# Block pairs of seven products in the Fourier phase of a hybrid mixer step on one Trainium2 core

## The chip, the core and the metric

The kernel runs on one core of a Trainium2 chip. The metric is the device time of one execution in microseconds (us). Five engines work side by side and meet only through semaphores: TensorE (PE in the rows, its weight loads PEld), VectorE (DVE), ScalarE (ACT), GpSimd (POOL) and SyncE (SP), which issues most DMAs. Each engine works through its own list of instructions in order; an instruction that waits holds up all behind it on that engine.

## The reference

Two layers of a mixer act on 640 tokens: 512 latent tokens of a 64-wide grid and 128 context tokens. In each layer a normalised, modulated input h (640 x 1024) feeds four branches; each is gated, projected to 1024 channels, weighted by a sigmoid merge gate and summed:

```python
(sg_u, sg_v, sg_gate, dq, dk, dv, d_gate, nq, nk, nv, n_gate, f_gate, merge) = jnp.split(h @ w_in, IN_SPLITS, axis=-1)
...
y_f = fourier_mix(h)   # real part of the orthonormal 2-D DFT over (positions, 256 channels), 4 channel groups
g = jax.nn.sigmoid(merge.reshape(b, s, N_BRANCH, D_MODEL))
mixed = (g[..., 0, :] * ((y_sg * jax.nn.silu(sg_gate)) @ p_sg)
         + g[..., 1, :] * ((y_diff * jax.nn.silu(d_gate)) @ p_diff)
         + g[..., 2, :] * ((y_na * jax.nn.silu(n_gate)) @ p_na)
         + g[..., 3, :] * ((y_f * jax.nn.silu(f_gate)) @ p_fnet))
out = rms_norm(mixed @ w_o, g_post)
return x + gate * out, new_ctx
```

The last two branches of this sum, the neighbourhood attention's (index 2) and the Fourier branch's (index 3), are what the text below calls M2/P2 and M3/P3; the products h @ w_in for f_gate are the steps F.

## The kernel before

Everything is computed in float32 with split operands: a number is kept as a rounded high part and the rest, and a product is three matmuls (high x high, high x low, low x high). h lies in SBUF with channels on partitions as `hT[:, part, k, token]`, part 0 high and 1 low, eight k of 128 channels. A second buffer of that shape, `act`, holds the branch outputs; the two change roles in the next layer.

The program is one list of steps, made by `plan()`; `layer_middle()` lists those of a layer. Every engine runs the same list and does its own part of each step, so the list is the order of each engine's queue. A step F or M multiplies 128 columns of w_in with h: 8 k x 3 terms x 2 halves of 320 tokens = 48 matmuls of 128x128x320. A step P multiplies a branch output with 128 columns of its projection (24 matmuls in branches 0 to 2, where two P steps share one weight slot, 48 in branch 3). F, M, P, FB and some others write to one of two pairs of PSUM banks in turn; a step's first matmul waits until the last use of its pair has been read (semaphores free0, free1). ScalarE makes the tanh of an M step; VectorE evicts a P step with two instructions (the gated product, then the addition to `mixed`).

Weights come as a stream of 512 KB tiles (1024 columns) through two raw buffers. For each, ScalarE copies the high part (`whi`) and VectorE subtracts it to get the low part (`wlo`, here called a split). There are five slots for the pair of them (SPLITS). ScalarE makes a slot's high part at the step where the slot four places ahead (AHEAD) is first used and the slot five places ahead has been used last, whichever is later; VectorE's split stands two steps behind (BEHIND), at the head of that step's part on VectorE. The first matmul that uses a slot waits for its split.

A fence precedes the Fourier phase: ScalarE and VectorE wait there for everything before. Then ScalarE loads the table of sines and cosines (LFN). The phase, by steps: branch(2), that is M 2,0, M 2,1, P 2,0, P 2,1 and so on, with DG and GR (a row of gates spread by matmuls) and the four FD among them; FA; four groups of F, F, FB; branch(3). FD (VectorE) adds high and low of two k of h and folds them into even and odd parts over channels and positions. FA multiplies the folds with the channel tables, 24 matmuls for the four groups; FB multiplies FA's result of one group with the position tables, two results U and V. ScalarE copies V to `Vs`; VectorE makes `less` = U - Vs and `more` = U + Vs, and from them, with the gate of step F, the branch's output z for two k (three pieces each, plus two one-row copies); ScalarE and VectorE split z into high and low parts. At the end MX turns `mixed` into the operand of the output projection (steps T wo0 and T wo1).

```python
last = branch(2)
...
for g in range(GROUPS):
    last.insert(4 + 4 * g, ("FD", g))
last.append(("FA",))
for g in range(GROUPS):
    last += [("F", "fgate", 2 * g), ("F", "fgate", 2 * g + 1), ("FB", g)]
last += branch(3)
```

Lines that the rows name: L1705 is the matmul of F, M and P, L1145 the split, L1536 the gated product of a P step, L1470 to L1480 FD, L1856 to L1888 FA and FB, L994 the copy to Vs, L1503 less and more, L1509 the row copy, L1474 an addition of FD, L1300 a rotary addition of the attention stage (its shape is of use), L766 and L771 GpSimd's split and power, L1186 and L1234 additions of VectorE with two SBUF inputs.

Of the kernel before, what the change touches and what calls it, by code (L numbers as in the profile page):

```python
# [12 lines left out]
P = 128  # L23
# [3 lines left out]
DEC = 512  # L27
# [15 lines left out]
for _name, _width in (("mix_o", 256), ("mix_e", P + 1), ("cos", 2 * NYQ), ("sin", 2 * NYQ), ("cosp", P), ("sinp", P),  # L43
# [122 lines left out]
PARTS = 4  # L166
DEFERRED = DEPTH * MODS - 2 * KT
# [106 lines left out]
def layer_middle(l):  # L274
# [43 lines left out]
    s += [("MX", k) for k in range(6, KT)] + [("FENCE",), ("LEND",)]
    return s + T("wo0")
# [55 lines left out]
def variant(step):  # L375
# [30 lines left out]
OPERAND = [("SG", 3), ("YT", "diff", 3), ("YN", 3), ("FB", GROUPS - 1)]  # L406
USES_D = {"F", "VT", "SG", "M", "P", "YT", "FB", "GR"}
# [7 lines left out]
class Plan:  # L415


    def __init__(self):
# [7 lines left out]
        slot = d = 0  # L426
        self.first_of_slot, self.last_of_slot = {}, {}
        chunk = {}
        for i, (l, step) in enumerate(self.seq):
            s = step[1] if step[0] == "PART" else step  # L430
            if s[0] in ("T", "TK", "FA"):
                since = 0

            if s[0] == "FG":
                self.buf[i] = self.buf[self.at[l, ("F", "dgate", s[1])]]
            end = self.at[l, s]
            self.cuts[end] = self.cuts.get(end, 0) + 1
            if self.cuts[end] == 1:
# [25 lines left out]
        for n in range(slot):  # L464
# [8 lines left out]
            self.issue.setdefault(max(i, floor), []).append(n)  # L473
# [6 lines left out]
        self.stream, self.entry = [], {}  # L480
        waiting = [(sum(first < i for first in self.first_of_slot.values()) + LEAD, ("D", s[1]))
                   for i, s in enumerate(self.steps) if s[0] == "DM"]
        for n in range(slot):
            while waiting and waiting[0][0] <= n:
                self.stream.append(waiting.pop(0)[1])
            self.stream.append(("W", n))
# [3 lines left out]
        for i, made in self.issue.items():  # L490
            for n in made:
                assert all(self.at[0, ("DM", d - ASIDE)] <= i for kind, d in self.stream[:self.entry["W", n]] if kind == "D" and d >= ASIDE)
# [1567 lines left out]
```

## Time and profile before

| | |
|---|---|
| time, median of 3 runs | 1973.95 us (1973.67 to 1979.42) |
| span of the profiled execution | 1970.2 us |
| TensorE busy | 1898.9 us, 96% |
| VectorE busy | 1058.3 us, 54% |
| ScalarE busy | 679.4 us, 34% |
| GpSimd busy | 54.0 us, 3% |
| Fourier phase of layer 0 | 658.7 to 940.4 us |
| Fourier phase of layer 1 | 1623.4 to 1905.1 us |

The profile is that of one execution; the span runs from its first to its last instruction. Matmuls are pipelined, so the time of one is read from the distance of starts, not from its duration. In the rows a bracket at the end gives how long the engine had been idle and what released it.

### The profile page before, as it was taken

What the parts mean: (1) busy time and instruction counts of PE and PEld (TensorE: products, weight loads), DVE (VectorE), ACT (ScalarE), POOL (GpSimd) and SP (SyncE); (2) the same over time, 40 slices, a digit from 0 to 9 for tenths busy, and PEclk for the clock granted to TensorE, in tenths of its full rate; (3) what the DMA queues carried; (4) which work ended last, traced back from release to release, by engine and by line L of the source; (5) the groups of instructions that cost most, each with busy time, mean ns of one, the idle gap of its engine ahead of it and who ended that gap; (6) DMA issues with size and microseconds to landing.
All of it is one profiled execution on the core that took longest, in us unless ns stands there. A gap on an engine that the chain in (4) does not pass through costs nothing.

```text
span 1970.2 us, 31247 instructions
## 1 busy us (share of the span) xinstructions
PE 1898.9 (96%) x12568; PEld 1763.4 (90%) x12568; DVE 1058.3 (54%) x1721; ACT 679.4 (34%) x1295; POOL 54.0 (3%) x63
## 2 busy tenths in 40 slices
PE   7899999999999999999979999999999999999997
PEld 4798888889999999999869889889999999999996
DVE  2588787644555554533454355666445546545243
ACT  5423355424433221323243234544334332222221
POOL 2300000000000000000010000000000000000000
PEclk9999999999999999999989999999999999999999
DMA  7453421122211221122322222111212112112241
GB/s 307 161 176 130 171 86 44 51 90 68 72 55 65 87 74 33 64 76 86 139 100 83 81 86 75 44 44 55 92 59 76 58 61 96 65 44 65 75 142 61
DMA packets 51103, 172.18 MB, mean 87 GB/s; under 512 B 6800, under 2 KB 7440, under 8 KB 50960
## 3 DMA queue, kind: packets, MB, share of 16 engines
q1 hardware_dynamic: 41024, 146.60, 21.3%
q10 hardware_dynamic: 9936, 23.59, 3.4%
q8 instruction: 100, 1.64, 0.3%
q14 instruction: 43, 0.35, 0.1%
HBM read 162.82 MB, written 7.34 MB: 86 GB/s over the span
## 4 chain that ended last, share of the span: by engine, by line
PE 44%; DVE 4%; ACT 1%; issue 1%; POOL 0%; DMA 0%; ACTq 0%; DVEq 0%; POOLq 0%
PE ps L1705 30%; PE ps L1578 3%; PE ps L1579 3%; PE ps L1580 3%; PE ps L1812 1%; PE ps L1831 1%; PE ps L1821 1%; DVE wlo L1145 1%; PE ps L1786 1%; PE ps L1771 1%; POOL stats L771 0%; DVE X L1560 0%; ACT Pm L1035 0%; ACT whi L824 0%; PE ps L1856 0%
## 5 line engine op out<-in xcount | busy, mean ns | idle before, releaser
L1705 PE MATMUL ps<-bufA,whi 128*128 128x320 f32 x2816 | 539.9, 314 | 14.8 <-DVE vn L1250 4.1
L1705 PE MATMUL ps<-bufB,whi 128*128 128x320 f32 x2816 | 537.2, 313 | 7.4 <-ACT gate_m L1070 3.8
L1705 PEld LDWEIGHTS ps<-bufA,whi 128*128 128x128 f32 x2816 | 441.8, 189 | 24.7 <-issue 18.6
L1705 PEld LDWEIGHTS ps<-bufB,whi 128*128 128x128 f32 x2816 | 439.2, 188 | 17.1 <-issue 11.0
L824 ACT ACTIVATE whi<-raw 128x1024 fp32r<-128x1024 f32 x224 | 237.5, 1060 | 338.6 <-DMA raw<-in_wstream 240.5
L1145 DVE TENSOR_TENSOR wlo<-raw,whi 128x1024 fp32r<-128x1024 f32 x216 | 264.7, 1225 | 128.8 <-ACT whi L824 111.5
L1705 PE MATMUL ps<-bufA,wlo 128*128 128x320 f32 x1408 | 322.6, 310 | 0.0
L1705 PE MATMUL ps<-bufB,wlo 128*128 128x320 f32 x1408 | 321.2, 309 | 0.0
L1705 PEld LDWEIGHTS ps<-bufA,wlo 128*128 128x128 f32 x1408 | 236.8, 189 | 0.0
L1705 PEld LDWEIGHTS ps<-bufB,wlo 128*128 128x128 f32 x1408 | 235.4, 188 | 0.0
L1536 DVE SCALAR_TENSOR_TENSOR z<-gate_m,ps 128x640 f32<-128x640 f32 x48 | 39.4, 821 | 178.1 <-PE ps L1705 177.4
L1070 ACT ACTIVATE gate_m<-ps 128x640 f32<-128x640 f32 x64 | 45.2, 706 | 160.7 <-PE ps L1705 148.8
L1578 PE MATMUL ps<-whi,bufA 128*128 128x512 f32 x240 | 96.4, 402 | 2.5 <-DVE z L1331 1.4
L1578 PE MATMUL ps<-whi,bufB 128*128 128x512 f32 x240 | 94.9, 395 | 0.2 <-DVE wlo L1145 0.2
L1580 PE MATMUL ps<-whi,bufA 128*128 128x512 f32 x240 | 94.4, 393 | 0.0
L1579 PE MATMUL ps<-wlo,bufA 128*128 128x512 f32 x240 | 94.2, 393 | 0.0
L1580 PE MATMUL ps<-whi,bufB 128*128 128x512 f32 x240 | 93.7, 391 | 0.0
L1579 PE MATMUL ps<-wlo,bufB 128*128 128x512 f32 x240 | 93.7, 390 | 0.0
L771 POOL TENSOR_TENSOR stats<-stats,neghalf 128x1 f32<-128x1 f32 (+1 forms) x38 | 32.3, 851 | 1851.3 <-DVE stats L1216 1182.7
L1124 DVE CUSTOM_DVE_ANT_0 mixed<-stage,mixed 128x1024 f32<-128x1024 f32 x64 | 78.4, 1225 | 2.8 <-DVE bufB L1132 0.6
L1025 ACT ACTIVATE Pm<-ps,nmax 128x384 f32<-128x384 f32 (+1 forms) x80 | 43.1, 539 | 64.0 <-DVE nmax L1370 63.7
L1054 ACT ACTIVATE AT<-ps 128x384 f32<-128x384 f32 (+1 forms) x80 | 35.9, 449 | 71.4 <-PE ps L1812 69.6
(228 smaller groups left out, 1962.1 us busy)
## 6 DMA issues: line engine op xcount, KB each, us to landing
raw<-in_wstream SPq DMA_DIRECT2D x224, 512.0 KB, 3.2
stage<-in_wstream SPq DMA_DIRECT2D x32, 512.0 KB, 4.6
stage<-in_w_mod SPq DMA_DIRECT2D x16, 512.0 KB, 12.7
out_y_sample<-X ACTq DMA_DIRECT2D x8, 512.0 KB, 2.6
Pm<-in_rpb ACTq DMA_DIRECT2D x12, 256.0 KB, 3.1
X<-in_x_sample SPq DMA_DIRECT2D x4, 512.0 KB, 5.3
xres<-in_x_sample ACTq DMA_DIRECT2D x4, 512.0 KB, 5.7
xres<-out_y_sample ACTq DMA_DIRECT2D x4, 512.0 KB, 5.7
```

The source lines that it names most:

```text
L771: pool.tensor_tensor(out, src, neghalf[:, 0:out.shape[-1]], ALU.pow).then_inc(sems["powd"], 1)
L824: act_e.activation(whi[:, s % SPLITS, :], raw[:, s % RAWS, :], ACT.Copy).then_inc(sems["hi"], 1)
L1025: act_e.activation(dst, src, ACT.Exp, bias=nmax[:, slot:slot + 1], accum_out=esum[:, slot:slot + 1]).then_inc(sems["expd"], 1)
L1054: act_e.activation(turned_sb[:, u % 2, 0:n], ps[:, 6 + u % 2, 0:n], ACT.Copy).then_inc(sems["atready"], 1)
L1070: act_e.activation(halves(gate_m[:, m % 2, :]), dsplit(b), ACT.Tanh, scale=0.5).then_inc(sems[f"free{b}"], 1)
L1124: yield dve.tensor_tensor_reduce(dots_out, src, rows[:, c, :], 0.5, 0.0, ALU.mult, ALU.add, mods[:, l, 2 * m + c:2 * m + c + 1])
L1145: dve.tensor_tensor(wlo[:, n % SPLITS, :], raw[:, n % RAWS, :], whi[:, n % SPLITS, :].bitcast(F32), ALU.subtract).then_inc(sems["lo"], 1)
L1536: dve.scalar_tensor_tensor(halves(dst), halves(gate_m[:, m % 2, :]), 1.0, dsplit(b), ALU.add, ALU.mult).then_inc(sems[f"free{b}"], 1)
L1578: pe.matmul(out, stat_hi, mov_hi, start=first, stop=False)
L1579: pe.matmul(out, stat_hi, mov_lo, start=False, stop=False)
L1580: return pe.matmul(out, stat_lo, mov_hi, start=False, stop=last)
L1705: ins = pe.matmul(ps[:, 2 * b + n, 0:HALF], wt[:, cols], src[:, part, base + k, n * HALF:(n + 1) * HALF], start=k == 0 and wt is hi and pa ...
```

## The change

The products of F, of M3 and of the second half of M2 (M2,4 to M2,7) are done two steps at a time. Weights (256 columns x 1024 channels) and h (1024 channels x 640 tokens) are cut in two along each axis, and the 2x2 block product is made of seven products of half size instead of eight (Strassen's scheme in Winograd's form). A step ("X", tag, m, p) is product p of the pair m, m+1: 4 k x 3 terms = 12 matmuls of 128x128x320, so 84 for a pair instead of 96.

Sums of h blocks: a step TB on GpSimd (eight additions of 1280 elements), then four steps TH, in which ScalarE and VectorE split the results. Sums of weight blocks: a step SS on VectorE for each pair (four additions of 512), behind product 2 of the pair ahead. The pair's tiles no longer go through the raw buffers; SP loads them into `pairs`, and a pair takes four weight slots (three of 1024 columns, one of 512) where it took two. The products go to banks 4 to 7; two of the seven are accumulated there, the other sums are made by VectorE (five additions of 320 elements, "uadd"). Gates of F are made from quarters: four tanh and four gate instructions of 320 for a pair.

The order changes: all FD come early, FA is cut into one step for each group, and FB's work on VectorE is cut into FB, FZ (two halves) and FY, which run between the products of the next pair. DG and GR move to the end of the layer. Nyquist row products become the steps FN and FL. The diff, cut to its core:

```diff
+    pair = lambda kind, m: [("X", kind, m, p) for p in range(PRODUCTS)]
+    s += [("M", 2, 0), ("FD", 0), ("TB",), ("M", 2, 1), ("FD", 1), ("P", 2, 0), ("P", 2, 1), ("FD", 2), ("M", 2, 2), ("FD", 3), ("M", 2, 3)]
+    s += [("P", 2, 2), ("TH", 0), ("TH", 1), ("TH", 2), ("P", 2, 3), ("TH", 3)] + [("FA", g) for g in range(GROUPS)]
+    s += pair("M2", 4) + [("FN",), ("P", 2, 4), ("P", 2, 5)]
+    s += pair("M2", 6) + [("FL",), ("P", 2, 6), ("P", 2, 7)]
+    def behind(steps, g):
+        return steps if g < 0 else steps[:2] + [("FZ", g, 0), steps[2], ("FZ", g, 1), steps[3], ("FY", g)] + steps[4:]
     for g in range(GROUPS):
+        s += behind(pair("F", 2 * g), g - 1) + [("FB", g)]
+    for m in range(0, KT - 2, 2):
+        s += behind(pair("M3", m), GROUPS - 1 if m == 0 else -1) + [("P", 3, m), ("P", 3, m + 1)]
+    s += pair("M3", KT - 2) + [("DG", 0)] + [("MX", k) for k in range(3)] + [("P", 3, KT - 2), ("GR", 0), ("DG", 1)]
+    s += [("MX", k) for k in range(3, 6)] + [("P", 3, KT - 1), ("GR", 1)]
...
+        at = s.index(("FD", 2) if ahead is None else ("X", *ahead, 2)) + 1
+        s.insert(at, ("SS", tag, m))
...
+UNIT = ((0, 0), (1, 1), (0, 1), (2, 0), (2, 1), (3, 0), (1, 0))
+                at = self.base[first] + UNIT[s[3]][0]
+                self.unit_of[i] = (at, UNIT[s[3]][1])
...
+                elif kind == "TB":
+                    for out, a, b, op in (
+                            (("T3", 1), ("B12", 0), ("B12", 1), ALU.add),
...
+                        pool.tensor_tensor(f32(*out), f32(*a), f32(*b), op).then_inc(sems["tsum"], 1)
+                        pool.wait_ge(sems["tsum"], count.own("tsum"))
...
+                    elif kind == "SS":
+                        dve.wait_ge(sems["pair0"], 16 * (n + 1))
+                        dve.wait_ge(sems["pair1"], 16 * (n + 1))
+                        if n:
+                            dve.wait_ge(sems["lo"], PLAN.first_slot(n - 1) + PAIR_SLOTS)
+                        a11, a12, a21, a22, s2, s1, s3, s4 = (pairs[:, u, :] for u in range(8))
+                        for out, a, b, op in ((s1, a21, a22, ALU.add), (s2, s1, a11, ALU.subtract),
+                                              (s3, a11, a21, ALU.subtract), (s4, a12, s2, ALU.subtract)):
+                            dve.tensor_tensor(out, a, b, op).then_inc(sems["sw"], 1)
...
+                    elif kind == "X":
+                        if p == 1:
+                            add(usum[:, 0, :], 5, usum[:, 0, :])
+                        elif p == 3:
+                            add(usum[:, 1, :], 6, usum[:, 0, :])
+                        elif p == 4:
+                            add(gate_m[:, 1, HALF:NTOK], 7, usum[:, 1, :])
+                        elif p == 5:
+                            add(gate_m[:, 0, HALF:NTOK], 5, usum[:, 1, :])
+                        elif p == 6:
+                            add(gate_m[:, 1, 0:HALF], 7, usum[:, 0, :])
+                        if tag == "F" and p in (3, 5, 6):
+                            gate_of((3, 5, 6).index(p))
...
+                    elif kind == "X":
+                        if p == 0 and (tag, m) == ("M2", 4):
...
+                            pe.wait_ge(sems["tlo"], count.before("tlo"))
+                        elif p == 0:
+                            pe.wait_ge(sems["gtanh"], count.before("gtanh"))
+                            if count.before("gated"):
+                                pe.wait_ge(sems["gated"], count.before("gated"))
+                        elif p in (1, 4):
+                            pe.wait_ge(sems["uadd"], 5 * at)
+                        elif p == 2:
+                            pe.wait_ge(sems["xcopy"], count.step("xcopy", first))
+                        elif p == 3 and at:
+                            pe.wait_ge(sems["uadd"], 5 * at - 3)
+                        elif p in (5, 6):
+                            pe.wait_ge(sems["uadd"], 5 * at + (1 if p == 5 else 3))
+                        out = ps[:, (4, 5, 4, 6, 7, 5, 7)[p], 0:HALF]
```

In the steps FB, FZ and FY VectorE does the work that FB held before: in FB the last gate, less and more; in FZ,0 the first z, two row copies and its low part; in FZ,1 the second z; in FY its low part. FA now copies 768 columns for each group on VectorE, into the bank pairs that the P steps use in turn.

## Rows read from the trace of the kernel before

**Rows 1.** The page's first part: busy time, share of span, instructions.
```profile
PE 1898.9 (96%) x12568; PEld 1763.4 (90%) x12568; DVE 1058.3 (54%) x1721; ACT 679.4 (34%) x1295; POOL 54.0 (3%) x63
```

**Rows 2.** Busy time by stretch: both Fourier phases, FA, and one F group.
```profile
core 0: us, PE busy (x) PEld busy (x) DVE busy (x) ACT busy (x) POOL busy (x), PEclk, DMA share, GB/s
748.80:757.30 8.50, 8.50 (x54) 7.51 (x52) 5.84 (x7) 1.06 (x1) 0.00 (x0) 1.00 0.36 125
810.50:827.70 17.20, 17.20 (x113) 16.37 (x112) 10.39 (x17) 5.50 (x7) 0.00 (x0) 1.00 0.18 62
658.70:940.40 281.70, 279.93 (x1903) 273.85 (x1902) 133.51 (x179) 71.58 (x83) 0.00 (x0) 1.00 0.21 72
1623.40:1905.10 281.70, 279.93 (x1903) 273.85 (x1901) 133.49 (x179) 71.56 (x83) 0.00 (x0) 1.00 0.21 71
```

**Rows 3.** Timeline of TensorE: start, duration, operation; an F group, an M pair.
```profile
810.63 0.84 PE L1705 MATMUL ps<-bufA,whi 128*128 128x320 f32 x4
...
824.80 1.03 PE L1882 MATMUL ps<-tabs,AB 128*128 128x257 f32 x4
...
827.72 0.83 PE L1705 MATMUL ps<-bufA,whi 128*128 128x320 f32 x4
...
855.96 0.75 PE L1705 MATMUL ps<-bufA,whi 128*128 128x320 f32 x4
...
870.03 0.75 PE L1705 MATMUL ps<-bufB,whi 128*128 128x320 f32 x4
```

**Rows 4.** VectorE's groups by form: shape, count | busy us, mean ns | idle before.
```profile
L1145 DVE TENSOR_TENSOR wlo<-raw,whi 128x1024 fp32r<-128x1024 f32 x216 | 264.7, 1225 | 128.8 <-ACT whi L824 111.5 <-DMA xres<-out_y_sample 4.4 <-DMA xres<-in_x_sample 4.4
...
L1474 DVE TENSOR_TENSOR EO<-z,AB 128x640 f32<-128x640 f32 x16 | 13.2, 825 | 0.5
...
L1300 DVE TENSOR_TENSOR qr<-rt 128x512 f32<-128x512 f32 x16 | 11.1, 692 | 0.6
...
L1503 DVE TENSOR_TENSOR diag<-ps,Vs 128x385 f32<-128x385 f32 x16 | 9.0, 560 | 7.2 <-ACT Vs L994 6.9
...
L1509 DVE COPY diag<-ps 1x385 f32<-1x385 f32 x8 | 4.4, 554 | 0.3
```

**Rows 5.** Timeline behind FB's end at 810.63: the copy to Vs, less and more.
```profile
810.96 0.49 ACT L994 ACTIVATE Vs<-ps 128x385 f32<-128x385 f32 x1 [1.85 <-PE ps L1888]
...
811.55 1.16 DVE L1503 TENSOR_TENSOR diag<-ps,Vs 128x385 f32<-128x385 f32 x2 [0.27 <-ACT Vs L994]
```

**Rows 6.** Opening of the phase: timeline rows, and the tables' DMA (KB, us to landing).
```profile
658.72 0.83 PE L1705 MATMUL ps<-bufA,whi 128*128 128x320 f32 x4
...
666.36 0.35 ACTq L828 DMA_DIRECT2D tabs<-in_dft  x1
...
676.69 0.82 DVE L1536 SCALAR_TENSOR_TENSOR z<-gate_m,ps 128x640 f32<-128x640 f32 x1 [6.09 <-PE ps L1705]
...
tabs<-in_dft ACTq DMA_DIRECT2D x2, 965.5 KB, 4.7
```

**Rows 7.** Timeline where GpSimd and VectorE meet, at 19 and at 992 us.
```profile
19.07 2.37 POOL L766 TENSOR_TENSOR wlo<-raw,whi 128x1024 fp32r<-128x1024 f32 x1 [2.43 <-ACT whi L824]
...
19.44 2.01 DVE L1186 TENSOR_TENSOR amul<-amul,gpre 128x4 f32<-128x4 f32 x1
...
992.68 1.22 DVE L1234 TENSOR_TENSOR bufB<-hz,bufB 128x1024 fp32r<-128x1024 f32 x1
...
992.79 1.52 POOL L771 TENSOR_TENSOR stats<-stats,neghalf 128x1 f32<-128x1 f32 x1 [3.91 <-DVE stats L1216]
```

**Rows 8.** TensorE behind an idle: timeline, then the stretch with its granted clock.
```profile
281.87 0.49 PE L1791 MATMUL ps<-cK,QT 64*128 64x128 f32 x4 [1.79 <-DVE yb L1396]
282.29 1.21 PE L1705 MATMUL ps<-bufA,whi 128*128 128x320 f32 x4
...
286.58 0.75 PE L1705 MATMUL ps<-bufA,whi 128*128 128x320 f32 x4
...
284.00:286.00 2.00, 2.00 (x10) 2.00 (x9) 1.90 (x4) 0.00 (x0) 0.00 (x0) 0.50 0.00 0
```

More of the change, by code:

```diff
@@ L485, in __init__ @@
                 self.stream.append(waiting.pop(0)[1])
-            self.stream.append(("W", n))
+            if n in self.raw_of:
+                self.stream.append(("W", n))
+            elif n in bases:
+                self.stream += [("Q", (bases[n], half)) for half in range(2)]
         assert not waiting
@@ L669, in program, with piece, mixed_rows, quarter @@
         XST, VST, YST = 1, 2, 3
-        both = diag[:].rearrange("p k c -> p (k c)")
-        less, more = both[:, 0:FOLDED], both[:, 512:512 + FOLDED]
+        more = Vs
+        lines = tabs[:, TABS["mix_o"].start:TABS["mix_o"].start + FOLDED]
+        def piece(layer, g):
+            return plains[1 - layer % 2][:, g % 2, 4 + 2 * (g // 2):6 + 2 * (g // 2), :]
+        def mixed_rows(layer, g):
+            return piece(layer, g).rearrange("p a t -> p (a t)")[:, 0:3 * 257].rearrange("p (j c) -> p j c", j=3)
+        def quarter(hT, name, part, k=slice(0, KT // 2)):
+            if name in ("T2", "T3", "T4"):
+                return combos[:, int(name[1]) - 2, part, k, :]
+            ks = slice(k.start + KT // 2, k.stop + KT // 2) if name in ("B21", "B22") else k
+            return hT[:, part, ks, 0:HALF] if name in ("B11", "B21") else hT[:, part, ks, HALF:NTOK]
+        def unit_source(n):
+            key = next(key for key, base in PLAN.base.items() if base <= n < base + PAIR_SLOTS)
+            at = 2 * (n - PLAN.base[key])
+            at = {0: 0, 2: 3, 4: 5, 6: 7}[at]
+            return PLAN.pair[key], pairs[:, at:at + (1 if at == 7 else 2), :].rearrange("p a c -> p (a c)")
         def tab(name, rows=P):
@@ L1889, in _ @@
+                        ins = pe.matmul(out[:, NYQ:FOLDED], AB[:, 2, 0:P], tab("sinp"), start=True, stop=True)
                         ins.then_inc(sems["dready"], 1)
@@ L1984, in weight_stream @@
             out[e] = across[:, 2 * KT + n]
-    def feature(a, c):
-        return rows(a[:, c:c + P]).transpose(1, 0, 2)
-    for s, i in PLAN.first_of_slot.items():
+        elif kind == "Q":
+            (l, _, tag, m), half = n
+            at = W_IN_AT["fgate"] if tag == "F" else W_IN_AT["merge"] + int(tag[1]) * D_MODEL
+            out[e] = feature(w_in[l], at + P * (m + half)).reshape(P, SLOT)
+    for s in PLAN.whole:
+        i = PLAN.first_of_slot[s]
         l, step = PLAN.seq[i]
```

436 lines of the change are left out of this document (311 added, 125 removed).

## Prediction

> **What bounds the kernel now.** I read the busy times first: TensorE is busy for 96% of the span [rows 1]. Then the stage: the stretch that the change rewrites lasts 281.7 us in each layer, and in it TensorE is busy for 279.9, VectorE for 133.5, ScalarE for 71.6 and GpSimd not at all [rows 2]. Then the pace of TensorE inside it: the 96 matmuls of a pair of merge steps take 870.03 - 855.96 = 14.07 us, 0.1466 us each, and the next step's first matmul follows the last without a gap [rows 3]. So a matmul taken out is worth 0.147 us as long as nothing else becomes late. A group of the Fourier branch (two F steps, then FB) takes 827.72 - 810.63 = 17.09 us, of it 2.92 for FB [rows 3]; VectorE has 10.4 us to do in such a group [rows 2]. Whether the gain arrives hangs on whether VectorE can still follow, so most of what comes is a walk along its queue.
>
> **What the change takes from TensorE.** Ten pairs per layer (2 of M2, 4 of F, 4 of M3) go from 96 to 84 matmuls: a pair is 12.32 us where it was 14.07, 1.76 less; 20 pairs give 35.2 us. A product (12 matmuls) lasts 1.76. FA, FN, FL and FB issue about the same matmuls as before, in another order; I count them as even (0.2 us gained). DG and GR move to the layer's end, where TensorE has P 3,6 and P 3,7 to cover VectorE's eight small instructions: even.
>
> **What it puts on VectorE.** Durations by form [rows 4]: 1024 elements 1.225 us, 640 0.825, 512 0.692, 385 0.560, the one-row copy 0.554; between 385 and 640 that is 1.04 ns per element on 0.16, so 320 elements are 0.49, 768 0.96, 1280 1.49. Dependent instructions follow each other by 0.035 more. In one F group VectorE then has: four splits (three of 1024, one of 512) 4.51; SS, four of 512, 2.92; five sums of 320, 2.65; four gates of 320, 2.12; less and more 1.19; FZ, six pieces, 2.52; two row copies 1.18; two low parts of z 1.72. Together 18.8 us, against 12.32 + 2.92 = 15.24 for TensorE. VectorE becomes the bound of the F groups, and 18.8 is already above the 17.09 of before.
>
> **One F group, walked.** T is the start of product 0. VectorE gets Vs at T+0.9 (as before: ScalarE starts 0.33 after FB's end, VectorE 0.59 later [rows 5]). Its queue from there, in the order of the steps and with a split ahead of the step two after its issue: less, more (T+2.1), splits of slots 2 and 3 (4.1), sum 1 (4.6), split of the next pair's slot 0 (5.9), z of FZ half 0 (7.1), row copies (8.3), its low part (9.2), SS (12.1), z of half 1 (13.4), split of the next pair's slot 1 (14.6), sum 3 and a gate (15.7), FY (16.5), sum 4 (17.1). TensorE has done products 0 to 5 by T+10.6, but product 6 accumulates into bank 7 and waits for sum 4: it starts at T+17.2 and ends at 18.9, FB at 21.8. Then the next group. VectorE's last gate, which the next product 0 also waits for, is done at 20.9, ahead of that. So 21.8 instead of 17.09, with TensorE idle for 6.6 us in the middle.
>
> That idle has a price of its own. After an idle of 1.79 us, TensorE's granted clock was 0.50 (1.2 GHz), and 18 matmuls from 282.29 to 286.58 took 4.29 us instead of 18 x 0.1466 = 2.64 [rows 8]: 1.65 us. With product 6 and FB behind the idle this is on the path: 23.5 us per group, 6.4 more than before. Three groups (g = 1 to 3) have that form: 19.3 us per layer. The pair M3,0 carries FZ of group 3 but no gates: sum 4 comes at 16.5, product 6 ends at 18.4, with the clock 20.0 instead of 14.07: 5.9.
>
> **The pairs with cover.** F,0 has no FZ: sum 4 at T+11.5, product 6 late by 0.9, a gain of 0.9 left of 1.76. M2,4 and M2,6 are late by 0.4 at product 6: 1.4 gained each. M3,2 and M3,4: product 1 waits for the split of its slot 1, which stands on VectorE behind the eviction of the P step that has just ended (0.3 + 1.72 + 1.26 = T+3.3 instead of 1.76), and product 6 by 0.4: 0.3 lost each; M3,6 even. Sum of these 3.1 gained.
>
> **The opening of the phase.** Before, the eviction of P 2,0 runs at 676.69, ahead of the first FD [rows 6], and no matmul waits. Now FD 0 and FD 1 stand ahead of it, and FD 0 waits for the tables: issued at 666.36, 4.7 us to land [rows 6], so 671.1. An FD is 4.6 us. M2,0 starts at 658.72 [rows 6]; with 7.04 us for an M step (48 matmuls) and 3.52 for a P step of M2 (24), M2,2 needs the bank of P 2,0 at 679.9.
>
> At the same time GpSimd runs TB, eight instructions of 1280 elements with both inputs in SBUF. The nearest row is 2.37 us for 1024 [rows 7]; 2.95 each, 24.4 with gaps. What they do to VectorE is in the same rows: an addition of 4 elements with two SBUF inputs took 2.01 us and ended at 21.45, when GpSimd's 2.37 from 19.07 was over (21.44); and at 992.79 GpSimd's one-element instruction took 1.52 us, ending 0.41 after VectorE's 1.22 from 992.68 [rows 7]. So each side held the other for a whole instruction. No row shows two long chains against each other, so I bound it: nothing (they overlap), or TB's rest behind 671.1, about 18 to 20 us, in series with VectorE. I take the series, as the rows show complete exclusion. Every large instruction of FD has two SBUF inputs: FD 0 ends near 666.4 + 24.4 + 4.6 - 1 = 694.4.
>
> The Trainium skill, page "SBUF — State Buffer", section "Who interferes with whom", states for this pair of engines an exclusive lock for the whole instruction, given by order of issue. By it, the two chains would take turns; [rows 7] agree as far as single instructions go, and no run here shows the turns. If VectorE went first each time instead, the sum would hardly change, since TH needs TB's results and M2,4 needs TH.
>
> From 694.4: split 1.26, FD 1 4.6, split 1.26, eviction 0.86: 702.4. TensorE idles from 679.9 to 702.5, then 1.65 for the clock: M2,2, M2,3, P 2,2, P 2,3 end at 725.2. VectorE behind 702.4: rest of the P evictions 2.6, split and FD 2 5.9, SS 2.9, FD 3 and a split 5.9 (719.7); eviction of P 2,2 from 722.0 to 723.7; four TH of 1.53 with two splits and the eviction of P 2,3 between: 733.6. FA 1 waits for that eviction (731.2), FA 2 and FA 3 for VectorE's copies of FA 0 and FA 1 (behind TH): M2,4 starts near 739 where it could, with 8.5 for FA as before [rows 2], at 700.9 + 8.5 = 709.4. Cost 30 us per layer. Without the exclusion, FD 0 ends at 676 and the same walk gives M2,2 late by 4 to 5, M2,4 by about 12.
>
> **Sum per layer:** +30 (opening) + 19.3 (F groups 1 to 3) + 5.9 (M3,0) - 3.1 (pairs with cover) - 0.2 = 51.9 us; both layers have the same durations before [rows 2], so 104 us. The profiled execution: 1970.2 + 104 = 2074; the median of the runs, 1973.95, stands 3.75 above that span, so **2078 us**.
>
> **Rivals.** (1) The forecast: VectorE binds, and TB holds it. 0.62; its own range is 2055 to 2105. (2) TB runs beside VectorE: only the opening changes, 12 instead of 30; 1973.95 + 2 x 34 = 2042. For it: the exclusion was seen with tiny instructions on one side. Against it: three more instances like the first at 29.62, 40.45 and 51.28, all complete. 0.15. (3) Faster: TensorE takes its 12 matmuls less per pair and nothing is late, 1973.95 - 35.2 = 1939. It decides at one place, sum 4 against product 6: VectorE's queue ahead of it would have to fit in 10.6 us where I count 17.1, and P 2,0 would have to be evicted by 679.9. For it: VectorE is idle for half of the stage today [rows 2]. Against it: the 18.8 us of a group are counted from rows, not estimated. 0.05. (4) Near even: VectorE binds in the F groups at its bare 18.8, the clock stays up, and the opening costs little: 4 x 1.7 lost against 10 gained per layer, with 5 to 10 for the opening: 1965 to 1985. 0.05. (5) Worse: tables and first pairs (1 MB more at the same moment) land late, GpSimd's strided instructions take more than 2.95, the clock falls more often: each 3 us at the opening and 2 us per group more, 2105 to 2135. 0.13. That the change does not do what it says: TensorE's instructions would then stay at 12568; by the code they fall by 240 and rise by a dozen. I give it nothing.
>
> **Chances.** A measurement tells about 0.3% from no change, 6 us. Slower by more: cases 1, 2, 5 and a part of 4: 0.91. Faster by more: case 3 and a little of 4: 0.06. Within: 0.03. The range takes case 1, case 2 from 2038 and the lower part of case 5: 2038 to 2110.
>
> **What would show it.** Right: TensorE's instructions near 12340, VectorE's share well up; in each F group one TensorE idle of 5 to 7 us ahead of product 6, released by VectorE's sum 4, and half clock behind it; an idle of about 20 us ahead of M2,2, released by VectorE; FD's additions two to four times longer in the profile while GpSimd runs TB. Wrong if F groups stay under 17 us, if M2,2 starts at 680, or if TB and FD keep their own durations side by side (then 2042).

## The result, and the profile after

The changed kernel takes 2092.0 us (median of four runs, 2090.3 to 2093.1) where the kernel before takes 1975.7 on the same chip: a ratio of 1.059, 95% interval 1.057 to 1.060. The profiled execution has a span of 2088.3 us, 118.1 more than before. The page's first line (busy time, share of the span, instructions; [rows 1] is the one of before):

```profile
PE 1897.4 (91%) x12352; PEld 1753.4 (84%) x12352; DVE 1250.9 (60%) x1987; ACT 744.6 (36%) x1411; POOL 105.0 (5%) x79
```

TensorE has 216 instructions less and is busy for the same time, because part of them run at half clock (a granted clock of 0.91 and 0.92 over the two phases, below, where it was 1.00 [rows 2]); it is idle for 120 us more. VectorE has 193 us more to do. The busy time by stretch (columns as in [rows 2]): one F group, then both Fourier phases.

```profile
804.56:827.92 23.36, 17.39 (x101) 16.23 (x100) 17.33 (x29) 8.22 (x13) 0.00 (x0) 0.85 0.14 46
662.12:1002.70 340.58, 280.69 (x1796) 269.99 (x1794) 230.69 (x314) 102.59 (x139) 25.54 (x8) 0.91 0.17 59
1685.42:2022.80 337.38, 278.00 (x1795) 267.46 (x1794) 231.59 (x314) 102.60 (x139) 25.56 (x8) 0.92 0.17 60
```

The phases take 340.6 and 337.4 us instead of 281.7: 58.9 + 55.7 = 114.6 of the 118.1. The other 3.4 us lie ahead of the first phase, which starts at 662.12 instead of 658.72. In the ten other kernels below the code ahead of that point is the same and it starts anywhere from 658.67 to 661.72, so all but 0.4 of this is the spread of that stretch, which the change leaves as it was.

What TensorE waited for, over the whole span (line, what ended the wait: us, times, longest):

```profile
PE ps L2109 <- DVE gate_m L1692: 51.7, 13, 6.0
PE ps L1938 <- DVE z L1765: 46.1, 4, 21.4
...
PE ps L2109 <- DVE wlo L1312: 8.8, 6, 1.5
PE ps L2120 <- DVE z L1765: 7.6, 2, 3.8
...
PE ps L2109 <- ACT usum L1140: 4.5, 2, 2.3
```

L2109 are the products of the pairs, L1938 the plain F, M and P steps, L2120 FA. The first row is product 6 waiting for the addition of product 4. The second is M2,2 waiting for the eviction of P 2,0 (21.4 and 21.3 in the two layers), and P 3,7 for that of P 3,6 (1.9 and 1.5).

**An F group.** TensorE, timeline around product 6 of F,2 (start, duration, operation, idle time before and what ended it):

```profile
815.05 0.31 PE L2109 MATMUL ps<-bufA,wlo 128*128 128x320 f32 x1
821.33 0.90 PE L2109 MATMUL ps<-combos,whi 128*128 128x320 f32 x2 [5.97 <-DVE gate_m L1692]
...
824.70 1.33 PE L2151 MATMUL ps<-tabs,plainB 128*128 128x257 f32 x4
```

VectorE in the same group:

```profile
813.47 2.87 DVE L1685 TENSOR_TENSOR pairs<-pairs 128x512 f32<-128x512 f32 x4
816.37 0.43 DVE L1734 SCALAR_TENSOR_TENSOR z<-Vs,gate_m 128x257 f32<-128x257 f32 x1
...
817.62 1.22 DVE L1312 TENSOR_TENSOR wlo<-pairs,whi 128x1024 fp32r<-128x1024 f32 x1
818.88 0.49 DVE L1692 TENSOR_TENSOR usum<-ps,usum 128x320 f32<-128x320 f32 x1
819.40 0.49 DVE L1700 SCALAR_TENSOR_TENSOR gate_m<-tmp,ps 128x320 f32<-128x320 f32 x1
819.93 0.83 DVE L1751 TENSOR_TENSOR bufB<-z,bufB 128x640 fp32r<-128x640 f32 x1
820.79 1.02 DVE L1692 TENSOR_TENSOR gate_m<-ps,usum 128x320 f32<-128x320 f32 x2
```

VectorE runs from 805.49 to 822.4 with hardly a gap. Product 4 was ready at 813.4, but its addition is the first of the two at 820.79, behind the weight sums, the second half of FZ, a split, the addition of product 3, a gate and FY. Product 6, 12 matmuls, then takes 3.37 us instead of 1.76, at half clock.

**The opening.** GpSimd's additions (TB):

```profile
670.85 6.01 POOL L906 TENSOR_TENSOR sums<-bufA 128x1280 f32<-128x1280 f32 x2 [264.13 <-issue]
676.94 3.43 POOL L906 TENSOR_TENSOR sums<-sums 128x1280 f32<-128x1280 f32 x1
680.45 3.41 POOL L906 TENSOR_TENSOR sums<-bufA 128x1280 f32<-128x1280 f32 x1
...
694.00 2.94 POOL L906 TENSOR_TENSOR sums<-sums 128x1280 f32<-128x1280 f32 x1
```

VectorE beside it, FD 0, and FD 1 behind it:

```profile
675.25 2.30 DVE L1638 TENSOR_TENSOR z<-bufA 128x640 f32<-128x640 f32 x1 [5.09 <-DMA tabs<-in_dft]
677.58 3.48 DVE L1638 TENSOR_TENSOR usum<-bufA 128x640 f32<-128x640 f32 x1
681.09 6.88 DVE L1642 TENSOR_TENSOR plainB<-z,usum 128x640 f32<-128x640 f32 x2
688.00 2.73 DVE L1645 COPY EOn<-plainB 128x2 f32<-128x2 f32 x1
...
694.24 3.78 DVE L1312 TENSOR_TENSOR wlo<-raw,whi 128x1024 fp32r<-128x1024 f32 x1
698.05 0.82 DVE L1638 TENSOR_TENSOR z<-bufA 128x640 f32<-128x640 f32 x1
```

The two engines take turns: an addition of 0.82 us takes 3.48 while GpSimd's stands in the way, a copy of two columns 2.73 instead of 0.17. Behind GpSimd's end at 696.94 the same operations are back at 0.82. So the eviction of P 2,0, done at 676.69 before [rows 6], comes at 703.93, and M2,2 starts at 704.90, 42.8 us after M2,0.

### The profile page after: what moved, and what is told of

The parts are those of the page before. It is cut to its first block, busy times and chain, and to the rows that moved or that the text cites. A ratio compares the mean times of both kernels' runs of the same rounds, so it can differ in the third digit from the quotient of the medians.

```text
span 2088.3 us, 31702 instructions
## 1 busy us (share of the span) xinstructions
PE 1897.4 (91%) x12352; PEld 1753.4 (84%) x12352; DVE 1250.9 (60%) x1987; ACT 744.6 (36%) x1411; POOL 105.0 (5%) x79
## 4 chain that ended last, share of the span: by engine, by line
PE 36%; DVE 10%; ACT 2%; issue 1%; DMA 1%; POOL 0%; ACTq 0%; DVEq 0%; SPq 0%; POOLq 0%
PE ps L1938 21%; PE ps L1809 3%; PE ps L1811 3%; PE ps L1810 3%; DVE wlo L1312 3%; PE ps L2109 2%; DVE pairs L1685 1%; PE ps L2045 1%; PE ps L2064 1%; PE ps L2054 1%; DMA pairs<-in_wstream 1%; PE ps L2019 1%; PE ps L2004 0%; ACT whi L945 0%; DVE plainA L1642 0%
## 5 line engine op out<-in xcount | busy, mean ns | idle before, releaser
L1938 PE MATMUL ps<-bufA,whi 128*128 128x320 f32 x2176 | 424.2, 317 | 36.4 <-DVE z L1765 22.9
L1938 PE MATMUL ps<-bufB,whi 128*128 128x320 f32 x2176 | 419.2, 315 | 28.9 <-DVE z L1765 23.2
L1938 PEld LDWEIGHTS ps<-bufA,whi 128*128 128x128 f32 x2176 | 345.3, 192 | 47.0 <-DVE wlo L1312 23.3
L1938 PEld LDWEIGHTS ps<-bufB,whi 128*128 128x128 f32 x2176 | 340.9, 189 | 39.0 <-DVE wlo L1312 23.2
L1938 PE MATMUL ps<-bufA,wlo 128*128 128x320 f32 x1088 | 251.1, 312 | 0.0
L1938 PE MATMUL ps<-bufB,wlo 128*128 128x320 f32 x1088 | 249.0, 310 | 0.0
L1938 PEld LDWEIGHTS ps<-bufA,wlo 128*128 128x128 f32 x1088 | 185.2, 191 | 0.0
L1938 PEld LDWEIGHTS ps<-bufB,wlo 128*128 128x128 f32 x1088 | 182.9, 189 | 0.0
L2109 PE MATMUL ps<-combos,whi 128*128 128x320 f32 x480 | 118.6, 336 | 61.0 <-DVE gate_m L1692 51.7
L2109 PEld LDWEIGHTS ps<-combos,whi 128*128 128x128 f32 x480 | 87.4, 206 | 66.9 <-DVE gate_m L1692 56.7
L945 ACT ACTIVATE whi<-pairs 128x1024 fp32r<-128x1024 f32 x80 | 76.4, 954 | 120.8 <-DVE pairs L1685 86.3
L1312 DVE TENSOR_TENSOR wlo<-pairs,whi 128x1024 fp32r<-128x1024 f32 x80 | 87.4, 1092 | 2.7
## 6 DMA issues: line engine op xcount, KB each, us to landing
stage<-in_w_mod SPq DMA_DIRECT2D x16, 512.0 KB, 12.7
```

The costliest lines, as they stand in the source:

```text
L945: act_e.activation(whi[:, s % SPLITS, 0:w], src, ACT.Copy).then_inc(sems["hi"], 1)
L1312: dve.tensor_tensor(wlo[:, n % SPLITS, 0:w], src, whi[:, n % SPLITS, 0:w].bitcast(F32), ALU.subtract).then_inc(sems["lo"], 1)
L1938: ins = pe.matmul(ps[:, 2 * b + n, 0:HALF], wt[:, cols], src[:, part, base + k, n * HALF:(n + 1) * HALF], start=k == 0 and wt is hi and pa ...
L2109: ins = pe.matmul(out, wt[:, slot % SPLITS, cols], quarter(hT, name, part, slice(k, k + 1)).rearrange("p a t -> p (a t)"), start=k == 0 an ...
```

## The experiments

Theory from the prediction: VectorE's queue sets the time, at the opening because GpSimd's additions hold it, in the F groups because the weight sums and FZ stand ahead of the addition that product 6 waits for. Rivals: the order alone makes the opening late, or VectorE's whole work, not its order, bounds the groups. Beside the runs stand the numbers of layer 0.

**GpSimd's additions cut to 8 columns.**

```diff
-                        pool.tensor_tensor(f32(*out), f32(*a), f32(*b), op).then_inc(sems["tsum"], 1)
+                        few = lambda x: quarter(hT, "B11", 0)[:, 0:1, 0:8].bitcast(F32)
+                        pool.tensor_tensor(sums[:, 0, 0, 0:1, 0:8], few(a), few(b), op).then_inc(sems["tsum"], 1)
...
-                        src = sums[:, 0, 0] if name == "B12" else sums[:, int(name[1]) - 2, 1]
+                        src = quarter(hT, "B11", 0).bitcast(F32)
...
```

> GpSimd's eight additions are cut from 1280 columns to 8, in their place and with their signals; what they should make is left out, and the split of the combinations reads a block of the operand instead. Theory (VectorE waits out every GpSimd addition, so FD 0 takes some 22 us instead of 4.6): FD 0's operations go back to 0.82, 0.83, 1.69, 0.17, 0.42 and 0.48 us; FD 0, FD 1 and two splits end near 687, so that M2,2 starts 25 to 28 us after M2,0 instead of 42.8, M2,4's product 0 some 61 to 66 after it instead of 80.7, and the whole takes 2092 - 2 x (15 to 20) = 2052 to 2062 us. Rival (the order alone costs: two FDs stand ahead of the evictions of P 2,0 and P 2,1, whatever GpSimd does): M2,2 still starts over 38 us after M2,0, and the time stays above 2084.

Measured 2056.2 us. VectorE at FD 0:

```profile
673.17 0.83 DVE L1639 TENSOR_TENSOR z<-bufA 128x640 f32<-128x640 f32 x1 [5.10 <-DMA tabs<-in_dft]
674.03 0.82 DVE L1639 TENSOR_TENSOR usum<-bufA 128x640 f32<-128x640 f32 x1
674.88 1.68 DVE L1643 TENSOR_TENSOR plainB<-z,usum 128x640 f32<-128x640 f32 x2
676.60 0.17 DVE L1646 COPY EOn<-plainB 128x2 f32<-128x2 f32 x1
```

M2,2 starts 25.9 us after M2,0, M2,4 63.4 after it. So of the opening's 30 us per layer, 17.3 are GpSimd's hold on VectorE. The other 12.7 stay. 8.3 of them are two waits of TensorE for evictions that stand in VectorE's queue (4.5 ahead of M2,2, 3.8 in the FAs), and most of the rest is half clock behind these; so they belong to VectorE's own work and order.

**The FDs behind the evictions, additions still on GpSimd.**

```diff
-    s += [("M", 2, 0), ("FD", 0), ("TB",), ("M", 2, 1), ("FD", 1), ("P", 2, 0), ("P", 2, 1), ("FD", 2), ("M", 2, 2), ("FD", 3), ("M", 2, 3)]
+    s += [("M", 2, 0), ("TB",), ("M", 2, 1), ("P", 2, 0), ("P", 2, 1), ("FD", 0), ("M", 2, 2), ("FD", 1), ("FD", 2), ("M", 2, 3), ("FD", 3)]
...
-        at = s.index(("FD", 2) if ahead is None else ("X", *ahead, 2)) + 1
+        at = s.index(("P", 2, 1) if ahead is None else ("X", *ahead, 2)) + 1
```

The second place keeps the first pair's weight sums behind P 2,1.

> Order only: FD 0 stands behind P 2,1, FD 1 and FD 2 behind M2,2, FD 3 behind M2,3; the additions stay on GpSimd. Theory (exclusion, and a VectorE queue that is full until M2,4): M2,2 starts 22 to 26 us after M2,0, since what stands ahead of the eviction of P 2,0 is now one split, but the same work is then late at the combinations and at the FAs: FD 0 starts near 690 instead of 675, M2,4's product 0 comes some 72 to 76 us after M2,0 instead of 80.7, the whole takes 2092 - 2 x (5 to 9) = 2074 to 2082 us. Rival (the order alone costs the 30 us): M2,4's product 0 comes 52 to 56 us after M2,0, the whole takes about 2040 us.

Measured 2079.8 us; M2,2 starts on time (21.2 us after M2,0), M2,4 75.7 after it. The wait has moved: TensorE now waits 12.4 us ahead of the first FA for the eviction of P 2,2, which stands behind the four FDs, and 4.5 ahead of P 2,2 for ScalarE:

```profile
PE ps L2120 <- DVE z L1765: 15.7, 2, 12.4
```

Order alone gives back 5 us of 30. VectorE under GpSimd's additions in this run:

```profile
676.65 0.82 DVE L1765 SCALAR_TENSOR_TENSOR z<-gate_m,ps 128x640 f32<-128x640 f32 x1 [5.18 <-PE ps L1938]
677.50 3.58 DVE L1769 TENSOR_TENSOR mixed<-mixed,z 128x640 f32<-128x640 f32 x1
```

**The same order, additions on VectorE.** The eight instructions are issued by `dve` instead of `pool`.

> The order of the run with the FDs behind the evictions, and the eight additions on VectorE instead of GpSimd, at the same place; nothing else. Theory (GpSimd holds VectorE up for longer than the additions would take VectorE): at 1.49 us each, the duration of the combinations' splits of the same shape, they take VectorE 12.2 us, of which some 5 lie in the wait for the tables; FD 0 starts near 689 instead of 698, M2,4's product 0 comes 66 to 69 us after M2,0 instead of 75.7, the whole takes 2079.8 - 2 x (7 to 9) = 2062 to 2066 us. Rival (VectorE's own work is what counts, and 12.2 us more of it cost as much as GpSimd's hold): M2,4's product 0 comes 74 us or more after M2,0, the time stays above 2075.

Measured 2065.9 us; M2,4 67.7 us after M2,0. The eight additions take VectorE 12.0 us (1.49 each) where they kept GpSimd busy for 25.5 us in the changed kernel and 27.3 in the run before this:

```profile
L1625 DVE TENSOR_TENSOR sums<-sums 128x1280 f32<-128x1280 f32 x4 | 6.0, 1492 | 0.1
L1625 DVE TENSOR_TENSOR sums<-bufA 128x1280 f32<-128x1280 f32 x4 | 6.0, 1492 | 0.1
```

Moved to the engine that is already the bound, they cost 8 us per layer less: what GpSimd took off VectorE was less than what it held up.

**The weight sums behind product 4.**

```diff
-        at = s.index(("FD", 2) if ahead is None else ("X", *ahead, 2)) + 1
+        at = s.index(("FD", 2) if ahead is None else ("X", *ahead, 4)) + 1
...
+            owner = next((key for key, base in self.base.items() if base + 1 == n), None)
+            if owner:
+                i = max(i, self.at[owner[0], ("SS", *owner[2:])])
```

> Order only: the four weight sums of the next pair stand behind the addition of product 4 instead of behind product 2, and ScalarE's copy of the block made of them goes with them. Theory (VectorE's queue up to the addition of product 4 sets product 6): the idle time ahead of product 6 falls by the sums' 2.9 us, from 5.97 to about 3.1 in the F groups and M3,0, from 1.2 and 0.9 to nothing in M3,2 and M3,4; per layer 4 x 2.9 + 2.1 = 13.7, the whole takes 2092 - 27 = 2065 us, down to 2052 where product 6 runs at full clock again (1.6 less each). Rival (VectorE's whole work per group, 17.3 us busy and 1 in gaps, or the late block, sets the group): product 1 of the next pair waits for its split for as long as product 6 waits less, and the time stays within 2086 to 2096.

Measured 2059.1 us. TensorE at product 6 of F,2:

```profile
813.75 0.56 PE L2112 MATMUL ps<-combos,whi 128*128 128x320 f32 x2 [2.57 <-DVE gate_m L1695]
```

The idle time falls from 5.97 to 2.57 and product 6 is back at full clock (1.87 us). A group takes 20.3 us instead of 23.6. Two signs that were not expected: product 0 of the next pair now waits 1.9 us for ScalarE's last tanh, and the stall of F,0 (below) is gone, while P 2,7 waits 1.55 us for ScalarE.

**The weight sums cut to 8 columns, in their old place.**

```diff
-                            dve.tensor_tensor(out, a, b, op).then_inc(sems["sw"], 1)
+                            w = slice(0, 512 if step[1:] == ("M2", 4) else 8)
+                            dve.tensor_tensor(out[:, w], a[:, w], b[:, w], op).then_inc(sems["sw"], 1)
```

> The four weight sums are cut from 512 columns to 8 for all pairs but the first of each layer, in their place behind product 2; the other columns keep the first pair's sums, so the products there are of other weights. Theory (queue up to the addition of product 4): they take some 0.6 us instead of 2.9, so product 6 waits 2.3 us less, 3.6 instead of 5.97 in the F groups; per layer 4 x 2.3 + 2 = 11, the whole takes 2092 - 22 = 2070 us, as much as moving them gives or a little less. Rival (VectorE's whole work bounds the group): this is faster than moving them by some 2 us in every group, 8 per layer.

Measured 2072.8 us, close to the 2070 expected, but the groups are not what was expected. Product 6 waits 3.9 us instead of 6.0, yet the groups of F,4 and F,6 still take 23.6 and 23.7: the half clock now lasts through FB. The stretch from product 6 of F,4 to the end of its FB (columns as in [rows 2], the granted clock is third from the right):

```profile
837.12:846.00 8.88, 8.88 (x26) 7.02 (x27) 2.44 (x5) 3.10 (x5) 0.00 (x0) 0.50 0.48 186
```

FB takes 5.6 us there instead of 2.9. Of the gain of 8.6 us in this layer, 8.2 lie in M3,0 and its P's (2.9), in M3,2 and M3,4 (2.7) and in F,2, the one group whose FB ran at full clock (20.8, so 2.6). Moving the sums is worth more than making them almost free. The rival had it the other way round; the order decides here, in part through the clock.

**Product 0's wait and the second block's split**, on top of the sums behind product 4.

```diff
+                if n - 1 in self.base.values():
+                    at = min(at, self.first_of_slot[n] - 2)
...
-                            pe.wait_ge(sems["gtanh"], count.before("gtanh"))
-                            if count.before("gated"):
-                                pe.wait_ge(sems["gated"], count.before("gated"))
+                            ahead = next(k for k, n in PLAN.pair.items() if n == at - 1)[1:]
+                            pe.wait_ge(sems["gtanh"], count.step("gtanh", (*ahead, 2)))
+                            if ahead[1] == "F":
+                                pe.wait_ge(sems["gated"], count.step("gated", (*ahead, 3)))
```

> On top of the weight sums behind product 4: product 0 of a pair waits for ScalarE's tanh of the pair's before product 2 and for its gate alone, the two that read its bank, not for all four; and VectorE splits the second block of a pair ahead of the last eviction before it instead of behind. Theory (both waits are of the order, with VectorE's work of 17.3 us and 1 in gaps per group as the next bound): product 0 of F,2 to F,6 and M3,0 starts at once instead of after 1.9 us, a group takes 18.4 to 18.8 us instead of 20.3; product 1 of M3,2, M3,4 and M3,6 starts at once instead of after 1.46 us, the pairs take 12.3 instead of 14.0; per layer 3 x 1.7 + 1.9 + 3 x 1.7 = 12, the whole takes 2059 - 24 = 2035 us, 2028 to 2042. Rival (VectorE is behind already): the wait at product 6 grows by as much as the one at product 0 falls, the M3 pairs alone gain, and the time is 2048 to 2052.

Measured 2048.4 us: the rival's number. M3,2, M3,4 and M3,6 take 12.31 us each, the seven products without a gap. But a group still takes 20.3 us. Product 0 starts at once, and product 2 waits instead (2.06 us, for ScalarE's copy of product 0), product 6 for 2.4 as before. The group, from FB to FB:

```profile
815.37:835.67 20.30, 15.87 (x101) 14.52 (x100) 17.32 (x30) 8.07 (x13) 0.00 (x0) 1.00 0.15 53
```

VectorE's timeline has one wait of more than 0.2 us in it, behind the last gate:

```profile
819.84 0.49 DVE L1724 SCALAR_TENSOR_TENSOR gate_m<-tmp,gate_m 128x320 f32<-128x320 f32 x1
822.13 0.56 DVE L1729 TENSOR_TENSOR less<-ps,Vs 128x385 f32<-128x385 f32 x1 [1.79 <-ACT Vs L1116]
```

17.32 busy, 1.2 between 30 instructions (0.04 each) and these 1.8 make the 20.3. The group is as long as VectorE's turn.

**VectorE's turn shortened**: the same kernel with the weight sums cut to 8 columns.

> The kernel with the weight sums behind product 4, the shorter wait of product 0 and the earlier split, and the weight sums cut from 512 columns to 8 for all pairs but the first of each layer (the products there are of other weights). Theory (VectorE's work sets the group's 20.3 us: 17.3 busy, 1.2 in gaps, 1.8 idle until ScalarE has copied Vs): a group takes 2.3 us less, 18.0; four places of a layer, so 2048 - 18 = 2030 us. Rival (a chain through ScalarE's copy of product 0 and the next pair's transfer sets the group): it stays within 19.8 to 20.5 us, and the time within 2042 to 2050.

Measured 2033.7 us. Groups at full clock take 17.8 and 17.4 us; one, with half clock again at its product 6, takes 19.8. The last two of these (columns as in [rows 2]):

```profile
821.24:841.00 19.76, 17.17 (x101) 15.94 (x100) 15.21 (x29) 9.15 (x14) 0.00 (x0) 0.91 0.24 86
841.00:858.40 17.40, 15.60 (x102) 14.51 (x100) 15.21 (x29) 7.03 (x11) 0.00 (x0) 1.00 0.25 88
```

VectorE is busy for 15.2 us where it was for 17.3, and the groups at full clock are shorter by 2.5 and 2.9. So VectorE's work sets the group, and even without the sums a group is not below the 17.09 of before [rows 3].

**All of it together.**

> The two before together: the additions on VectorE, the FDs behind the evictions, the weight sums behind product 4, the shorter wait of product 0, the second block split earlier. Theory (opening and groups are separate places): the gains add, some 28 and 57 us from 2092, the whole takes 2007 us, 1998 to 2018, still slower than before by 1 to 2%, since the opening keeps some 15 us per layer and the F groups stay bound by VectorE's 18.4 us against 17.09. Rival (what is gained at the opening comes back in the groups): above 2025.

Measured 2019.5 us, ratio 1.022 (1.021 to 1.024): 72.5 us less than the change as it was made. The two gains by themselves are 26.1 and 43.6, together 69.7, so they add. The expectation was 12 us too low, for the most part because it took the groups to be 18.4 to 18.8 where they take 19.5 to 20.3.

**Pairs for M3,2, M3,4 and M3,6 alone.**

```diff
-    s += pair("M2", 4) + [("FN",), ("P", 2, 4), ("P", 2, 5)]
...
-        s += behind(pair("F", 2 * g), g - 1) + [("FB", g)]
...
+        s += [("F", "fgate", 2 * g)] + [("FN",)] * (g == 0) + [("TH", g - 1)] * (g in (1, 2)) + [("F", "fgate", 2 * g + 1)]
+        s += [("FL",)] * (g == 0) + [("FB", g), ("FZ", g, 0), ("FZ", g, 1), ("FY", g)]
+    s += [("M", 3, 0), ("M", 3, 1), ("TH", 2), ("P", 3, 0), ("TH", 3), ("P", 3, 1)]
...
```

> Block pairs only where the P's stand beside them: M3,2, M3,4 and M3,6, with the orders of the run before the last; F, M2, M3,0 and M3,1 are plain as in the kernel before, the additions on VectorE, one beside each M2, the combinations' splits beside F,2, F,4 and the P's of M3,0 and M3,1. Theory (a pair pays where VectorE has room for its sums): each pair takes 12.3 us instead of 14.08, 5.3 per layer, less some 2 for the diagonals that stay at the end of the layer; the whole takes 1976 - 2 x 3.4 = 1969 us, 1963 to 1974, 0.3% faster than before. Rival (the additions, the splits and the sums displace evictions in M2 and F): a wait of VectorE's evictions in M2 or the F groups over 3 us per layer, and the time is 1976 to 1990.

Measured 1975.0 us, ratio 0.9997 (0.9988 to 1.0006): even, and 1 us above the range that was expected. The pairs take 12.31 us each as expected and the F groups 17.1, but the short steps wait. All of TensorE's waits in the phase of layer 0:

```profile
PE ps L2126 <- DVE z L1770: 3.1, 1, 3.1
PE ps L1943 <- DVE z L1770: 1.5, 1, 1.5
PE ps L1943 <- DVE gate_m L1470: 1.3, 1, 1.3
```

These are FA 1, P 3,7 and F,1: each takes over the bank of the step two places ahead, and the one step between (FA 0, GR 0, FN) is too short to cover that one's eviction. That of P 2,7, for FA 1, stands behind FD 3 as well.

**The short steps spread.**

```diff
-    s += [("FA", g) for g in range(GROUPS)]
...
+    s += [("M", 2, 2), ("TB", 2), ("M", 2, 3), ("TB", 3), ("P", 2, 2), ("FA", 0), ("FD", 1), ("P", 2, 3)]
...
-    s += pair("M3", KT - 2) + [("DG", 0)] + [("MX", k) for k in range(3)] + [("P", 3, KT - 2), ("GR", 0), ("DG", 1)]
...
+    s += pair("M3", KT - 2) + [("DG", 0), ("MX", 0), ("P", 3, KT - 2), ("GR", 0), ("MX", 1), ("MX", 2), ("DG", 1)]
...
```

> The kernel with pairs for M3,2, M3,4 and M3,6 alone, in another order: each FA and the FN stand between the two P's of a group of M2 or behind F,0, so that no two short steps follow each other; at the end of the layer two of the three operand halves that stood ahead of the eviction of P 3,6 stand behind it, and two of those ahead of P 3,7's. Theory (the 5.3 us that the three pairs gain per layer were lost in three waits of the order: 3.1 ahead of an FA, 1.3 behind FN, 1.5 ahead of P 3,7): these waits go but for some 0.5, per layer 5.4, the whole takes 1975 - 11 = 1964 us, 1960 to 1968, 0.6% faster than before. Rival (the VectorE work displaced comes up as waits elsewhere): M2 or the F groups lose what the three places gain, 1970 to 1976.

Measured 1964.7 us, ratio 0.9946 (0.9932 to 0.9959): 0.5% faster than the kernel before, and faster than the change as it was made. The two phases (columns as in [rows 2]) are 5.1 and 4.8 us shorter than before:

```profile
661.37:938.02 276.65, 274.93 (x1880) 268.62 (x1877) 172.39 (x235) 83.10 (x102) 0.00 (x0) 1.00 0.22 73
1621.63:1898.51 276.88, 275.00 (x1880) 268.62 (x1878) 172.38 (x235) 83.11 (x102) 0.00 (x0) 1.00 0.22 73
```

Of the three waits, 0.5 us ahead of an FA is left; GR 1 has a new one of 1.3 for its diagonals.

## Why the prediction was right, and where it was off

The prediction of 2078 us stands 14 us below the result, inside the range and inside its own case (2055 to 2105). Step by step, per layer in us:

| step | predicted | layer 0 | layer 1 |
|---|---|---|---|
| M2,2 behind M2,0 | 43.8 | 42.8 | 42.7 |
| M2,4 behind M2,0 (50.7 without waits) | 80.3 | 80.7 | 79.7 |
| M2,4 / M2,6 | 12.7 | 12.9 / 12.8 | 12.9 / 12.8 |
| F,0 with FB | 16.2 | 19.3 | 18.3 |
| F groups 1 / 2 / 3 | 23.5 | 23.4 / 23.6 / 23.8 | 23.0 / 23.4 / 23.7 |
| M3,0 | 20.0 | 20.0 | 19.6 |
| P 3,0 and P 3,1 | 14.1 | 14.9 | 15.0 |
| M3,2 / M3,4 | 14.4 | 15.5 / 15.2 | 15.4 / 15.4 |
| P 3,7's wait | 0 | 1.9 | 1.5 |
| phase, more than before | 51.9 | 58.9 | 55.7 |

In layer 0 the lines together (M2,2 is part of M2,4) are 8.7 us over the prediction and the phase 7.0. Most of the difference is a wait in the kernel before, of M2,5 for an eviction. The sum had no term for it, the new order does away with it, and so the total came out better than its terms:

```profile
711.78 0.82 PE L1705 MATMUL ps<-bufA,whi 128*128 128x320 f32 x4 [1.77 <-DVE z L1536]
```

**What bounds.** Right, and shown by taking the cause away: GpSimd's hold and its size (17.3 us per layer; the prediction had 30 for the opening with it and 12 without, so 18), the weight sums ahead of the addition of product 4 (3.3 us in each group when moved), VectorE's turn as the length of a group (shortening it shortens the group).

**The walk of the F group** was right to 0.3 us with terms that were off against each other. VectorE's turn was put at 18.8; it is 17.33 busy and 1.0 in gaps. The row copies take 0.35 us, reading SBUF now, where those of before read PSUM and took 0.55; and TensorE was idle for 5.97 us, not 6.6. The clock cost 1.6 in product 6, as taken, and 0.3 to 0.7 more in FB (3.2 to 3.6 us instead of 2.92), beyond the walk's price. That these made up for each other is luck.

**The opening** came out within 1 us, though not as described: FD 0 did not wait until TB was over but took turns with it, and ended 32.1 us after M2,0 instead of 35.7; the split behind it then took 3.78 us. The sum is the same, as the prediction said of the two ways.

**F,0**, a term mis-sized by 3 us, is a wait that the walk did not have. ScalarE, with what it waited for:

```profile
789.66 1.06 ACT L945 ACTIVATE whi<-pairs 128x1024 fp32r<-128x1024 f32 x1 [7.37 <-DMA pairs<-in_wstream]
790.75 0.44 ACT L1140 ACTIVATE usum<-ps 128x320 f32<-128x320 f32 x1
```

The copy of product 0 (L1140), which product 2 needs, stands on ScalarE behind the copy of the first block of the next pair, F,2. Its transfer is issued at 784.94, when the split of F,0's second block at 783.69 has ended, and that split stands behind the eviction of P 2,6. TensorE waits 2.26 us at 791.24, and behind that the clock is half. In the run with the sums behind product 4 the transfer is issued at 781.78, just as long behind the start of P 2,6 (6.9 us); but ScalarE's copy of it starts 3.6 us later instead of 4.7, P 2,7 has waited 1.55 us, and the seven products of F,0 take 12.3 us instead of 16.3. With those sums cut to 8 columns P 2,7 does not wait, the copy starts 4.7 us behind the issue and the wait of F,0 is back (2.28 us). So the order of the sums alone does not remove it, and what sets the time of the transfer is open.

**M3,2 and M3,4**: the wait at product 1 was foreseen and is 1.46 to 1.47 us; product 6 waits 0.9 to 1.2, not 0.4, so the pairs lose 1.2 to 1.4 each instead of 0.3 (0.2 by the prediction's own terms). Splitting the second block one step earlier took the first wait away entirely (12.31 us).

**The end of the layer** was costed at nothing with P 3,6 and P 3,7 named as cover. The cover was for VectorE's eight small instructions, but with them two splits and three operand halves stand in VectorE's queue ahead of the eviction of P 3,6, which comes 2.9 us after that step's end:

```profile
993.89 0.82 PE L1938 MATMUL ps<-bufB,whi 128*128 128x320 f32 x4 [1.90 <-DVE z L1765]
```

P 3,7 takes over that bank, with only GR 0 (1.7 us) between. In the last run, where two of the three operand halves stand behind the eviction, this wait is gone.

**The clock behind M3,0's product 6** runs 0.8 us into P 3,0, which the sum had left out.

The rival that GpSimd runs beside VectorE falls with the first experiment, the one of 1939 us with the walk. The two of 1965 to 1985 and of 2105 to 2135 fall by the time itself. The deciding point of the fast one was named rightly: sum 4 against product 6. That TensorE's matmuls can indeed be had for 12.31 us a pair is shown where VectorE has room.

## What to carry to other kernels

Trading matmuls for additions pays only where the engine that adds has room within the same stretch: here a group of F lost 1.76 us of matmuls and gained 7 us of VectorE work, while the pairs beside full P steps kept all of their gain. Count, for each stretch, the queue of the adding engine from the first operand to the result that the next product needs, and put what is not needed there behind it. GpSimd, which made VectorE's additions of 0.82 us take up to 3.48, was no place to unload VectorE to; and of a step moved to a "covered" place, ask what stands behind it in every queue it is issued to.

## What the runs showed of the hardware

**GpSimd and VectorE.** In the run with the FDs behind the evictions, GpSimd had these additions while VectorE did the two instructions shown there:

```profile
674.38 2.97 POOL L906 TENSOR_TENSOR sums<-sums 128x1280 f32<-128x1280 f32 x1
677.43 2.98 POOL L906 TENSOR_TENSOR sums<-bufA 128x1280 f32<-128x1280 f32 x1
```

VectorE's eviction at 676.65, which reads one operand from SBUF and one from PSUM, took its usual 0.82 us beside the first; the addition of two SBUF operands at 677.50 took 3.58, until the second was over and 0.7 longer. The Trainium skill, page "SBUF — State Buffer", section "Who interferes with whom", says the same: outside its two-port modes, a VectorE instruction with at most one SBUF input does not contend with GpSimd, while one with two contends with a GpSimd instruction that reads SBUF, and the loser waits for the whole instruction. The rows agree on both. So these two engines do not meet only through semaphores, as the section on the chip has it. The copy of two columns (one SBUF input) that took 2.73 us instead of 0.17 shows that a copy can be held as well. The same section of the Trainium skill names copies among the instructions that can enter a two-port mode and so contend.

**TensorE's clock.** The length of the idle time did not tell by itself what followed. Behind 5.97 us the granted clock was 0.50 (1.2 GHz) for the 3.4 us of product 6 of F,2 and 0.91 on average over the FB behind it; behind 3.87 us it was 0.50 for 8.9 us in one group of the run with the sums cut in their old place, and for product 6 alone in another; behind 2.57 us product 6 ran at 1.00 (2.4 GHz); and [rows 8] show 0.50 behind 1.79. Product 2 of F,0, in the changed kernel, started at half clock behind 2.26 us in layer 0 (24 matmuls in 5.12 us) and ran at full clock behind 2.22 us in layer 1 (3.62). With the sums moved and cut, TensorE resumed behind 2.59 us at full clock and fell to half within the same product:

```profile
834.65 0.56 PE L2116 MATMUL ps<-combos,whi 128*128 128x320 f32 x2 [2.59 <-DVE gate_m L1698]
835.04 0.35 PE L2116 MATMUL ps<-combos,wlo 128*128 128x320 f32 x1
835.19 0.73 PE L2116 MATMUL ps<-combos,whi 128*128 128x320 f32 x2
```

What else decides was not tried. For a sum it means that shortening an idle time can lengthen the slow stretch behind it: in the groups of F,4 and F,6 of the run with the sums cut in their old place, the whole 2.1 us gained at product 6 were lost so.
